# Filler matmuls of 256 columns in the empty slots of the first and the last head pair of a hybrid attention and RWKV-7 backbone

## What was changed

In the inverse of the first pair each of the ten empty state-step slots gets one matmul of a constant 128x128 matrix of ones with 256 columns of constants, written to PSUM bank 6 and read by nobody. In the inverse of the last pair each of the eight empty low-rank slots gets the same matmul, written to bank 7.

```diff
                 def step(s):
                     if p:
                         state_step(p - 1, s)
+                    else:
+                        keep_warm(1, bank(6), 256)
 
                 def piece(i):
                     if p < PAIRS - 1:
                         lora_piece(p + 1, i)
+                    else:
+                        keep_warm(1, bank(7), 256)
```

## What the kernel has to compute

```python
def rwkv_scan(state0, f, d, emit, reverse):
    ...
    def update(S, w_t, k_t, v_t, a_t, b_t):
        sa = jnp.einsum('bhvk,bhk->bhv', S, a_t)
        return S * w_t[:, :, None, :] + sa[..., None] * b_t[:, :, None, :] + v_t[..., None] * k_t[:, :, None, :]
    ...
    def step(S, inp):
        S = update(S, *inp[1:])
        return S, jnp.einsum('bhvk,bhk->bhv', S, inp[0])
    s_fin, ys = lax.scan(step, state0, (jnp.moveaxis(f['r'], 1, 0),) + xs, reverse=reverse)
    return s_fin, jnp.moveaxis(ys, 0, 1)

def ab_mixer(hl, hc, row, col, lp, need_ctx_out):
    pl = hl @ lp['w_in']
    ...
    for d in range(2):
        rev = d == 1
        s_ctx, yc_d = rwkv_scan(state0, fc, d, need_ctx_out, rev)
        _, yl_d = rwkv_scan(s_ctx, fl, d, True, rev)
        ...
    rw_l = rwkv_output(ys_l[0] + ys_l[1], fl, lp)
    out_l = jnp.concatenate([att_l, rw_l.astype(att_l.dtype)], axis=-1) @ lp['w_out']

def conv_mixer(h, w_in, conv_w, w_out):
    gate_b, gate_c, u = jnp.split(h @ w_in, 3, axis=-1)
    return (gate_b * conv3_centred(gate_c * u, conv_w)) @ w_out

def sq_relu_mlp(h, w1, w2):
    return jnp.square(jax.nn.relu(h @ w1)) @ w2
```

## The kernel as it stood

| | |
|---|---|
| time, median of 3 runs | 1674.22 us (1668.71 to 1676.91) |
| the profiled execution | 1667.99 us, span 1666.2 us |
| TensorE matmul busy | 1559.7 us (94%) |
| TensorE weight load busy | 1281.8 us (77%) |
| VectorE busy | 697.6 us (42%) |
| ScalarE busy | 565.1 us (34%) |
| GpSimd busy | 862.9 us (52%) |
| mean granted TensorE clock | 0.974 |

### One profiled run, no edit

How to read it: one execution, slowest core, us unless ns; L and a number is a source line. 1 busy time by engine, 2 the same in 40 slices (tenths; PEclk the granted TensorE clock), 3 DMA queues, 4 the chain that set the end, 5 groups by cost and what they waited for, 6 DMA issues and landing times. The chain is left out here.

```text
span 1666.2 us, 35349 instructions
## 1 busy us (share of the span) xinstructions
PE 1559.7 (94%) x15550; PEld 1281.8 (77%) x15550; DVE 697.6 (42%) x1113; ACT 565.1 (34%) x811; POOL 862.9 (52%) x404
## 2 busy tenths in 40 slices
PE   4899999988888888999999999999999999999996
PEld 2688868867686876878888888878878788888885
DVE  1433256667675854662121212660166512112135
ACT  3523366543434332334132313233223423222220
POOL 0532213098968561547888788844443444444441
PEclk9999999998999999999999999989999999999998
DMA  7322001032313121215434443312221222222221
GB/s 327 134 75 85 1 1 51 2 104 83 126 54 104 55 105 60 83 69 177 148 133 149 151 147 134 124 51 101 101 101 51 101 94 87 99 101 101 101 76 51
DMA packets 23624, 162.26 MB, mean 97 GB/s; under 512 B 2624, under 2 KB 3264, under 8 KB 4800
## 3 DMA queue, kind: packets, MB, share of 16 engines
q1 hardware_dynamic: 21904, 154.09, 26.4%
q10 hardware_dynamic: 1584, 6.13, 0.9%
HBM read 157.71 MB, written 2.10 MB: 96 GB/s over the span
## 5 line engine op out<-in xcount | busy, mean ns | idle before, releaser
L215 POOL TENSOR_TENSOR v<-raw,v 128x1024 fp32r<-128x1024 f32 x154 | 372.2, 2441 | 369.2 <-ACT v L209 369.2
L232 PE MATMUL bank<-hm,v 128*128 128x512 f32 x1680 | 382.3, 389 | 0.0
L232 PEld LDWEIGHTS bank<-hm,v 128*128 128x128 f32 x1680 | 315.3, 188 | 65.5
L232 PE MATMUL bank<-hid,v 128*128 128x512 f32 x1536 | 350.3, 389 | 0.0
L232 PEld LDWEIGHTS bank<-hid,v 128*128 128x128 f32 x1536 | 288.1, 188 | 59.7
L209 ACT ACTIVATE v<-raw 128x2048 fp32r<-128x2048 f32 x77 | 147.5, 1915 | 410.8 <-PE bank L232 396.9
L2368 DVE TENSOR_TENSOR bank<-bank,rl 128x512 f32<-128x512 f32 x64 | 44.7, 699 | 254.6 <-ACT rl L2339 254.6
L1074 POOL TENSOR_TENSOR raw<-raw,cs 128x2048 f32<-128x2048 f32 x24 | 86.7, 3614 | 105.2 <-issue 64.5
L215 POOL TENSOR_TENSOR w<-raw,w 128x1024 fp32r<-128x1024 f32 x20 | 49.6, 2498 | 126.3 <-ACT w L209 126.3
L542 PE MATMUL bank<-h,w 128*128 128x512 f32 x600 | 109.6, 342 | 0.0
L2382 DVE TENSOR_TENSOR yb<-bank,yb 128x512 f32<-128x512 f32 x47 | 32.5, 692 | 173.1 <-PE bank L232 173.1
(11 more groups left out here) (393 smaller groups left out, 2402.7 us busy)
## 6 DMA issues: line engine op xcount, KB each, us to landing
raw<-w_in SPq DMA_DIRECT2D x119, 1024.0 KB, 4.9
mraw<-wm_in SPq DMA_DIRECT2D x16, 1024.0 KB, 4.9
raw<-wm_in SPq DMA_DIRECT2D x3, 1024.0 KB, 16.2
xres<-x_in ACTq DMA_DIRECT2D x1, 2048.0 KB, 9.4
yb<-wm_in SPq DMA_DIRECT2D x2, 1024.0 KB, 20.1
mixed_in<-wm_in SPq DMA_DIRECT2D x2, 1024.0 KB, 23.6
xres<-x_in SPq DMA_DIRECT2D x1, 2048.0 KB, 7.8
out_T<-xres ACTq DMA_DIRECT2D x8, 256.0 KB, 2.0
```

What stands on the lines that cost most here:

```text
L215: i = nc.gpsimd.tensor_tensor(W[1][n % 2][:, k:k + 4], raw[n % 2][:, k:k + 4], W[0][n % 2][:, k:k + 4].bitcast(F32), SUB)
L232: last = nc.tensor.matmul(bank(b(s, m), 0, hi - lo), W[w][s][:, k, m * P:(m + 1) * P], H[h][:, k, lo:hi], start=(k == 0 and w == h == 0), ...
```

## Forecast, written ahead of the run

TensorE was taken to bound the stretches where the change acts. First pair 5.7 - 1.4 and last pair 5.0 - 2 gave about 7 us on 1674.2, so 1681 us, with a range of 1672 to 1688.

## Timing with the edit

Slower: a run takes 0.53% more time than it did.

The kernel with the change took 1679.55 us (median; 1669.02 to 1693.37), the kernel before on the same chips 1670.95 us (1665.07 to 1681.46). The ratio is 1.0053, with a 95% interval of 1.0036 to 1.0071: 0.5% slower. The profiled execution took 1677.04 us, with a span of 1675.3 us against 1666.2.

What follows compares the result with a forecast made beforehand.

Steps and rivals of the forecast that it cites:

- In the first pair nine of ten fillers cost 0.63 us each, 5.7 us, and 1.4 us of clock come back.: First pair's inverse: nine fillers delay TensorE 5.7 us, one hides behind VectorE's scan; busier slots return 1.4 us of clock.
- In the last pair eight fillers cost 5.0 us, less 2 us in the issue gap.: Last pair's inverse: eight fillers at 0.63 us cost 5.0 us; the 1.99 us instruction gap may absorb some 2 us.
- Sum about 7 us, 1681 us.: Whole kernel: 5.7 - 1.4 + 5.0 - 2, about 7 us on 1674.2, so 1681 us.
- The rival, that the clock gains more than the fillers cost.: Fillers prevent first-pair clock falls and a later one, 1.5 to 3 us each: 1668 us; faster by over 0.5%: 0.09.

## Looking back

### Why the prediction was right on the time and wrong on the cause

**The main cause.** The kernel became 8.6 us slower (ratio 1.0053, 1.0036 to 1.0071). It is the 72 instructions that the 18 fillers put into TensorE's stream that cost this, not the work that the fillers do. With fillers of one column instead of 256 the kernel lost as much (1680.43 us, ratio 1.006 [1.0034, 1.0085]), and so it did with waits of the same number of instructions and no filler at all (1681.67 us, 1.0069 [1.0045, 1.0093]). Added instructions move the places at which TensorE stands still for its next instructions: in all eleven profiles every such gap in the four pairs and the closing loop stands at the same number, 194 or 195, of a piece of 256 recorded instructions. With the whole change kept and 216 idle instructions added in front (216 and the 40 of the first pair's fillers are 256, so the code between the first pair and the last pair's inverse is back at its old place in these pieces), the four pairs and the closing loop took 333.4 us, against 333.0 before and 340.0 with the change. In five profiles with 72 or 76 instructions more they took 337.4 to 343.5 us, in four with none, 4, 32 or 40 more 332.0 to 334.1.

**How far this is shown.** In the total the 216 instructions in front brought nothing back: 1678.22 us, ratio 1.0047 [1.0031, 1.0064]. They held TensorE's first matmul back by 20 us, and the first pair began 8.5 us later than before, which would account for it, though one profile without them began nearly as late, at 332.56 us. So the gain is shown in the stages of one profile alone. The clock agrees with it: the mean granted clock of the 12 runs was 0.979, as against 0.973 and 0.974 in two sets of runs of the change. How moved places become time is open as well. The kernel with waits had most of its loss in the first pair (86.77 instead of 79.84 us, at a granted clock of 0.84 instead of 0.94), the one with fillers of one column in a closing loop at low clock (20.65 instead of 13.21 us), the change in neither.

**What such a place is worth.** In the last pair's chunk matrices, which the change does not touch, the gaps marked issue were 2.76 us before and 6.39 us with the change, before other matmuls. The length is not fixed by the place: with fillers of one column the same places had 2.94 us. The Trainium skill, "Runtime: NRT & Kernel Launch", section Instruction fetch mechanics, says that an engine's instructions are refilled in 16 KiB blocks of 256 instructions and that crossing a boundary is "mostly hidden". The trace agrees with the first: the queue for instructions moved 1.87 MB in 114 packets, 16.4 KB each, and the gaps lie whole multiples of 256 instructions apart, give or take one. It agrees with the second only by the count: in the kernel before 22 of the 74 places in the four pairs and the closing loop showed a gap, but these gaps took 25.6 of 333.0 us.

**"In the first pair nine of ten fillers cost 0.63 us each, 5.7 us, and 1.4 us of clock come back."** Wrong in both sizes. The first pair took 79.84 us before and 79.84 us with the change. The inverse grew by 1.4 us (41.91 to 43.34), the results shrank by 1.1 (18.65 to 17.52), since the clock did not fall at all there (granted clock 0.94 before, 1.00 after). The clock is not sure to hold, though: in a second profile of the change it fell in this stretch as before (0.94), which then took 80.25 us. With the five fillers ahead of it VectorE's second scan began 1.3 us later from the pair's start, not 5 x 0.63 = 3.2, and it then took 3.31 instead of 4.60 us, so that TensorE's wait behind it ended at the same place, 45.9 us after the pair's start, in both. The wait went from 3.93 to 2.00 us: what these fillers had delayed, the wait behind the shorter scan took up. Why the scan was shorter is open; it took 3.16 us in the second profile of the change and 5.04 us with waits. The Trainium skill, "TensorE: Matmul & The Clock Gate", section What's actually happening of Part 1, says that the default state is throttled and that activity releases the throttle. The first profile of the change fits that, with a granted clock of 1.00 once the slots were filled; the second, with the same slots filled and 0.94, shows that these fillers were not enough to make sure of it.

**"In the last pair eight fillers cost 5.0 us, less 2 us in the issue gap."** The net of 3 us looked right, as the inverse grew from 36.56 to 40.07 us, but it isn't theirs. With the last pair's fillers alone it took 37.09 us and the kernel 1.0007 [0.9984, 1.003] of before, and with the whole change and one more filler behind the inverse, ahead of the closing loop, the inverse took 35.66 us. Why it took 40 us in both profiles of the change alone is open. The eight fillers alone make TensorE busy for 3.4 us more (0.43 each, not 0.63), and nearly all of that fell into time in which it had stood still. The step that failed is to price a filler by its spacing in the closing loop and to take stretches without idle time in the rows for stretches without slack.

**"Sum about 7 us, 1681 us."** The measured 8.6 us and 1679.55 us lie close, and that is luck: the predicted sum had only time inside the slots, and two thirds of the traced loss, 7.1 of 10.6 us from the first pair on, lie in stages without a filler. The loss of 0.53% also falls just inside "slower by over 0.5%", which had been given 0.36, and not inside the likeliest case, within 0.5%, with 0.55.

**The rival, that the clock gains more than the fillers cost.** In the first pair gain and cost were about even. But the mean granted clock over all runs on one chip fell from 0.978 to 0.974 with the change, and to 0.970 with waits only: elsewhere more low-clock time came, for example 17.10 instead of 14.50 us for the norm ahead of the convolution layer at a granted clock of 0.55 instead of 0.66.

**What stays open.** Why the first pair's fillers alone cost 1.0029 [1.0004, 1.0054], and how the norm's low clock depends on the code: it took 17.10 us with the change, 16.68 us with the first pair's fillers alone, 14.90 us with the change and 216 instructions in front, 14.30 us with the last pair's fillers alone. The closing loop, which in the profile with fillers of one column ran at the low clock (20.65 instead of 13.21 us), is not the main cause: both profiles of the change had it at 13.21 us. With the change, a filler ahead of it gave 1.0044 [1.002, 1.0067] against 1.0071 [1.0044, 1.0097], and these overlap.

### What to carry to other kernels

In a long unrolled stream of short matmuls, price added instructions twice: by the time they take and by what they do to the places where the engine waits for code, and test the second with waits of the same number of instructions. Compare like stages cut at the same instructions, also those that the change doesn't touch, and do so for the control too: here the waits lost as much in all as the change, but mostly in another stage. 72 cheap instructions cost half a per cent here, so a gain or loss of that size need not carry over to the next version of the kernel.

### What the runs showed of the hardware

- In all eleven profiles every gap over 0.15 us marked issue in the four pairs and the closing loop stands at number 194 or 195 of a piece of 256 of TensorE's recorded instructions. Only some of these places show a gap: 22 of 74 in the kernel before.
- The places of the issue gaps repeat to the matmul between two kernels with the same number of instructions ahead, whether these are matmuls with their weight loads or waits (gaps of 3.08, 1.65 and 1.29 us with waits, 2.80, 1.92 and 1.28 us with fillers, before the same groups). Their lengths need not repeat: 0.33 and 2.61 us, and no third gap, with fillers of one column.
- 216 instructions that only raise a semaphore held TensorE's first matmul until 34.14 us where it otherwise began at 14.02 us. They stand 0.15 us apart in the trace.
- With fillers of one column in the slots, the closing loop fell to the low clock and stayed there to its end, though its filler and state steps left TensorE busy for 19.59 of 20.65 us:

```profile
646.71:667.36 20.65, 19.59 (x165) 12.21 (x165) 5.62 (x21) 0.00 (x0) 0.00 (x0) 0.59 0.30 113
```
